# Three of the eight counts of the top-256 search move from VectorE to ScalarE as sums of signs

## The chip, the cores and the metric

One NeuronCore of a Trainium2 chip runs the whole program. The metric is the device time of one execution in microseconds (us), and of several executions the median. The five engines are PE (TensorE; its weight loads are listed apart as PEld), DVE (VectorE), ACT (ScalarE), POOL (GpSimd) and SP (SyncE). Each works through its own instructions in order, and they meet at semaphores only.

## The reference

One inference step of a one-layer decoder: a shared input projection, dilated window attention, sparse attention ("DSA"), cross-attention to a memory, an output projection. All data are float32. The change is in the sparse attention of the 4096 prompt tokens. Cut to what matters:

```python
dots  = einsum('nthd,nsd->ntsh', qi, ki) * 64 ** -0.5        # 8 indexer heads
score = einsum('ntsh,nth->nts', relu(dots), wi) * 8 ** -0.5  # one score a query and key
score = where(admissible, score, -inf)                       # causal
_, sel = top_k(score, 256)                                   # the 256 best keys of each query
s = einsum('ntkgd,ntjkd->ntkgj', qg, kg) * 64 ** -0.5        # 6 query heads, 2 key heads
p = softmax(where(sel_ok, s, -inf))
o = einsum('ntkgj,ntjkd->ntkgd', p, vg)
```

## The kernel before, in words

The program runs in stages one after another: memory projection, token projection, window attention, sparse attention (`attend_sparse`), two stages for the sampled tokens, output projection. Only `attend_sparse` is touched.

It takes the queries in 32 tiles of 128 (a query is a partition) and doesn't gather: for each tile it finds the cut that leaves 256 keys a query, turns that into a bias of 0 or -1e30 over all keys seen, and does full attention under this bias. L = 128 (t + 1) keys are seen by tile t. Keys come in chunks of 512, so tile t has t // 4 + 1 chunks.

All engines walk through the same hand-written order of **slots**. `n` counts tile and head (6 heads a tile), `g` the chunk; a slot is one (n, g). Tile t has 6 (t // 4 + 1) slots: 6 at first, 48 at the end. Three tiles are in work at once. In the slots of tile t:

- PE (L1548 to L1557) turns the exponentials of head n-2 (`turn`, L1527), makes the scores of head n (`scores`, L1501), its share of the indexer's products of tile t+2 (`index`, L1510), and then the products with the values (`values`, L1537). The last needs ACT's copy of the turned block (`pT_out`, L1576).
- ACT copies the turned block (L1576), stores a head's output (L1608), applies relu to the indexer's products (`relus`, L1585), then does a `statistic` if the slot has one, and then, in even chunks only, the exponentials of head n-1 (`exps`, L1568).
- DVE adds the bias to the scores and takes the minimum (`biased`, L1645), inverts a sum, adds up the indexer's relus (`add_index`, L1678), and then does a **part** of the search of tile t+1, if the slot has one.

Scores and indexer products share a ring of four PSUM banks: PE can start the fifth product only when DVE (`biased`) or ACT (`relus`) has emptied the first.

The search of a tile has 14 parts (`PARTS`), spread evenly over all slots but the last one of the tile before: part 0 is `centre` and part 1 is `begin`, for which ACT takes a sum and a sum of relus over the L scores (`statistic` 0 and 1, L1594 and L1598); parts 2 to 9 are `count` 0 to 7; then come `mask`, `next_eight`, `take` and `make_bias`. Part i stands in slot i (ns - 1) // 14 of the ns slots. A `count` is one pass over the tile's L scores that counts those above the guess (L1696) and then, but for the last count, a chain of small operations on columns (L1704 to L1719), each waiting for the one before, that narrows the bracket and makes the next guess. At the tile's end `finish` looks whether any query's count is still over 4 off 251.5; if so, DVE does a slow search with 24 more passes (L1761), and everything waits for it. `col` holds the columns: W and W+1 are minus and plus the guess, CNT the count. `G` receives the pass's elementwise result, which no one reads after counts 0 to 6.

Of the kernel before, what the change touches and what calls it, by code (L numbers as in the profile page):

```python
# [27 lines left out]
ALU = mybir.AluOpType  # L28
ACT = mybir.ActivationFunctionType
AX = mybir.AxisListType  # L30

P = 128
# [12 lines left out]
TOPK = 256  # L45
# [1236 lines left out]


AIM, COUNTS, SLOW_ROUNDS = 251.5, 8, 24
PARTS = COUNTS + 6
(SUM, POS, SD, MU, MU_, W, W_1, W_2, W_3, PEN, PEN_1, W2, W2_1, W2_2, W2_3, V, V_1, V_2, V_3, DEV, DS, DS_1, RS, ST, CNT,
 BAD, RMIN, RMAX, RANGE, MID, MARGIN, HI, LO, KTH, RK, FEW, MANY, T1, CUT, REST, FLOOR) = range(41)
SLOW_STEPS = 22 + 3 * SLOW_ROUNDS
STEPS = 73 + SLOW_STEPS


def attend_sparse(nc, ins, outs, scr):
# [15 lines left out]
    def tile_of(n):  # L1308
        return n // HEADS
# [25 lines left out]
    def parts_here(n, g):  # L1335
# [4 lines left out]
        s, ns = place[n, g]  # L1340
        return [i for i in range(PARTS) if i * (ns - 1) // PARTS == s]

# [17 lines left out]
    for n in range(NH + LOOK):  # L1360
        for g in range(slots_of(n)):
# [6 lines left out]
            if asks_here(n, g):  # L1368
                t = n // HEADS + 1
# [3 lines left out]
    with ExitStack() as ctx:  # L1373
# [11 lines left out]
        X = sb("X", [P, 2, SEQ])  # L1385
        Y = sb("Y", [P, SEQ])
        G = sb("G", [P, SEQ], BF16)
# [3 lines left out]
        bias = sb("bias", [P, 2, SEQ], BF16)  # L1391
# [5 lines left out]
        col = sb("col", [P, 48])  # L1397
        search = sb("search", [P, NT, 6])
        signs = sb("signs", [P, 16])
# [18 lines left out]
        step, stats, asked, told, picked = (sem(n) for n in ("step", "stats", "asked", "told", "picked"))  # L1418
# [141 lines left out]
        def _(act):  # L1560
# [27 lines left out]
            def statistic(t, i):  # L1588
                L = P * (t + 1)
                if i == 0:  # L1590
                    act.wait_ge(idx_added, first_sum[t + 1])
                    if t > 2:
                        act.wait_ge(picked, t - 2)
                    act.activation(G[:, 0:L], X[:, t % 2, 0:L], ACT.Copy, accum_out=col[:, SUM:SUM + 1])\  # L1594
                        .then_inc(stats, 1)
                else:
                    act.wait_ge(step, STEPS * (t - 2) + 1)
                    act.activation(G[:, 0:L], X[:, t % 2, 0:L], ACT.Relu, bias=col[:, MU:MU + 1],  # L1598
                                   accum_out=col[:, POS:POS + 1]).then_inc(stats, 1)

            def out(n):
                t, p = tile_of(n), n % 2
# [8 lines left out]
            for n in range(NH + LOOK):  # L1611
                for g in range(slots_of(n)):
                    if n >= LOOK and g < n_chunks(tile_of(n - LOOK)):
                        pT_out(n - LOOK, g)
                    if g == 0 and n > LOOK:
                        out(n - LOOK - 1)
                    for t, k in index_share(n, g):
                        relus(t, k)
                    for i in parts_here(n, g):
                        if i < 2:  # L1620
                            statistic(n // HEADS + 1, i)
                    if 1 <= n <= NH and g % 2 == 0 and g < n_chunks(tile_of(n - 1)):
                        exps(n - 1, g // 2)
# [3 lines left out]
        def _(dve):  # L1627
            def c(i, n=1):
                return col[:, i:i + n]
# [3 lines left out]
            def link(ins_):  # L1633
                done[0] += 1
                ins_.then_inc(step, 1)
                dve.wait_ge(step, done[0])
# [42 lines left out]

            def centre(t):  # L1680
                L = P * (t + 1)
                dve.wait_ge(stats, 2 * (t - 2) + 1)
                link(dve.tensor_scalar(c(MU, 2), signs[:, 0:2], c(SUM), 1.0 / L, ALU.mult, ALU.mult))

            def begin(t):
                L, x = P * (t + 1), X[:, t % 2, :]
                dve.wait_ge(stats, 2 * (t - 2) + 2)
                dve.tensor_tensor(x[:, L - P:L], x[:, L - P:L], causal[:, :], ALU.add)
                dve.tensor_copy(c(V + 2, 2), search[:, t, 4:6])
                link(dve.tensor_scalar(c(SD), c(POS), 2 * 1.2533141 / L, None, ALU.mult))  # L1690
                dve.scalar_tensor_tensor(c(V, 2), signs[:, 4:6], c(SD), c(MU, 2), ALU.mult, ALU.add)
                link(dve.scalar_tensor_tensor(c(W, 2), search[:, t, 0:2], c(SD), c(MU, 2), ALU.mult, ALU.add))

            def count(t, k):
                L = P * (t + 1)
                link(dve.tensor_scalar(G[:, 0:L], X[:, t % 2, 0:L], c(W + 1), None, ALU.is_gt, ALU.add,  # L1696
                                       accum_out=c(CNT)))
                if k == COUNTS - 1:
# [2 lines left out]
                    link(dve.tensor_scalar(c(BAD), c(DEV), 16.0, None, ALU.is_gt))  # L1701
                    dve.sem_inc(asked, 1)
                    return
                link(dve.scalar_tensor_tensor(c(W + 2, 2), c(CNT).to_broadcast([P, 2]), AIM, signs[:, 2:4],  # L1704
                                              ALU.subtract, ALU.mult))
                if k == 0:
                    dve.tensor_tensor(c(DEV), c(W + 2), c(SD), ALU.mult)
                link(dve.tensor_scalar(c(PEN, 2), c(W + 2, 2), 0.0, 1.0e30, ALU.is_lt, ALU.mult))
# [79 lines left out]
            def finish(t):  # L1788
# [14 lines left out]
                dve.sem_inc(picked, 1)  # L1803
                assert done[0] == STEPS * (t - 1), (done[0], t)

# [491 lines left out]
def shape_tables():  # L2297


    f = np.float32  # L2300
# [13 lines left out]
    u, t = np.arange(PAST + P)[None, :], (np.arange(NDEC) % TDEC)[:, None]  # L2314
# [6 lines left out]
    slope = math.sqrt(2.0 * math.pi) * np.exp(0.5 * z * z) / seen  # L2321
    search = np.stack([-z, z, -slope, slope, seen - AIM, np.full(SEQ, AIM)], axis=1)
    search = search.reshape(NT, P, 6).transpose(1, 0, 2).astype(f)
    signs = np.tile(np.concatenate([[-1, 1, 1, -1, 3, 5, 0, 0], TOPK - np.arange(1, 9)]), (P, 1)).astype(f)
    causal_s = np.where(np.arange(P)[None, :] <= t, 0.0, NEG).astype(f)
    pow2 = np.tile(2.0 ** -np.arange(ROUNDS + 1), (P, 1)).astype(f)
    ranks = np.tile(np.arange(1, 9), (P, 1)).astype(f)
# [57 lines left out]
```

## Time and profile before

| | us |
|---|---|
| median of 3 runs | 7709.02 (7690.98 to 7713.96) |
| the profiled execution, its own time | 7715.47 |
| its span, first to last instruction | 7713.8 |
| PE busy in it | 6263.9 (81%) |
| DVE busy | 4020.6 (52%) |
| ACT busy | 2709.8 (35%) |

The sparse attention runs from about 2576 to 6358 us of the span. The `finish` of tile t can be seen as a small conversion on DVE (L1792, 30 times, 2648.1 to 6029.0 us), and these instants cut the stage into the tiles: what lies between 5368.2 and 5549.7 us is the work in the slots of tile 28, with the search of tile 29. "Searched tile" below is the tile whose search runs. Three tiles, 23, 29 and 31, take the slow search in this execution.

In the profile a line shows an engine's busy time; "idle before" is the time in which that engine did nothing before these instructions, and the name behind the arrow is what ended it. PE's matmuls are pipelined, so its busy time is not its peak rate.

### The profile page before, as it was taken

The numbers are of one execution on the slowest core, as the hardware profiler recorded it, in microseconds if no ns is written. First come the engines' busy times: TensorE is split into PE (matmuls) and PEld (weight loads), VectorE is DVE, ScalarE is ACT, GpSimd is POOL, SyncE is SP. The second block draws the span as 40 slices with busy tenths as digits, with TensorE's granted clock in tenths as the row PEclk, the third lists the DMA queues.
The fourth block names the chain that finished last, engine by engine and source line by source line (L and its number), as shares of the span: only waits on it lengthen the run. The fifth ranks groups of instructions, "written<-read, shape, count | busy, mean of one in ns | idle before, by whom it ended". The sixth has DMA issues, their size and how long they took to land. (4 is left out here: it accounts for less than half of the span.)

```text
span 7713.8 us, 83525 instructions
## 1 busy us (share of the span) xinstructions
PE 6263.9 (81%) x27915; PEld 3719.1 (48%) x27915; DVE 4020.6 (52%) x9630; ACT 2709.8 (35%) x5872; POOL 113.3 (1%) x179
## 2 busy tenths in 40 slices
PE   6999999989999678898898828988738272859898
PEld 3444444446676445555555515555415151345344
DVE  1111111115555588887777787766887931210454
ACT  1222222214455445555555515555324130000232
POOL 0000000000000000000000000000000000000000
PEclk8999999999999899999999969999869675979899
DMA  2111111123000200000000000000000002020443
GB/s 113 48 47 48 48 48 48 48 64 104 29 34 27 77 20 15 10 11 10 10 10 6 6 5 6 6 10 6 3 0 4 0 5 66 1 71 14 155 156 123
DMA packets 261574, 291.90 MB, mean 38 GB/s; under 512 B 57684, under 2 KB 226644, under 8 KB 260180
## 3 DMA queue, kind: packets, MB, share of 16 engines
q1 hardware_dynamic: 226052, 238.26, 9.8%
q0 software_dynamic: 12368, 40.71, 1.4%
q10 hardware_dynamic: 22784, 8.40, 0.4%
q8 instruction: 184, 3.01, 0.2%
q14 instruction: 186, 1.52, 0.1%
HBM read 179.78 MB, written 109.60 MB: 38 GB/s over the span
## 5 line engine op out<-in xcount | busy, mean ns | idle before, releaser
L453 PE MATMUL t_zp<-t_w,t_xT 128*128 128x512 f32 (+1 forms) x3696 | 1443.3, 551 | 42.5 <-DVE t_w L406 42.5
L1510 PE MATMUL p_SC<-p_ikT,p_iq 128*128 128x512 f32 (+3 forms) x2272 | 1108.6, 593 | 349.0 <-DVE p_mc L1645 347.8
L1537 PEld LDWEIGHTS p_OP<-p_bv,p_PT 128*128 128x128 f32 x6336 | 869.9, 200 | 674.9 <-ACT p_PT L1576 378.0
L1537 PE MATMUL p_OP<-p_bv,p_PT 128*128 128x64 f32 x6336 | 859.0, 279 | 252.6 <-ACT p_PT L1576 252.5
L1501 PE MATMUL p_SC<-p_bkT,p_bq 128*128 128x512 f32 (+3 forms) x1728 | 876.2, 590 | 199.5 <-DVE p_mc L1645 199.2
L453 PEld LDWEIGHTS t_zp<-t_w,t_xT 128*128 128x128 f32 x3696 | 662.5, 192 | 778.5 <-issue 735.6
L1585 ACT ACTIVATE p_relu<-p_SC 128x512 f32<-128x512 f32 (+3 forms) x1136 | 634.8, 564 | 1100.5 <-PE p_SC L1510 975.6
L1510 PEld LDWEIGHTS p_SC<-p_ikT,p_iq 128*128 128x128 f32 x2272 | 434.8, 200 | 910.0 <-DVE p_mc L1645 480.4
L1645 DVE CUSTOM_DVE_ANT_0 p_S<-p_SC,p_bias 128x512 f32<-128x512 f32 (+3 forms) x864 | 554.2, 645 | 363.8 <-PE p_SC L1501 304.8
L1678 DVE SCALAR_TENSOR_TENSOR p_X<-p_relu,p_iw,p_X 128x1024 f32<-128x1024 f32 (+7 forms) x546 | 608.4, 1114 | 203.7 <-ACT p_relu L1585 197.4
L1576 ACT ACTIVATE p_PT<-p_TP 128x512 f32<-128x512 f32 (+3 forms) x864 | 480.8, 557 | 607.5 <-PE p_TP L1527 606.3
L1696 DVE TENSOR_SCALAR_CACHE_REDUCE p_G<-p_X,p_col 128x384 bf16<-128x384 f32 (+29 forms) x240 | 609.6, 2540 | 0.7
L288 ACT ACTIVATE t_z<-t_zp,t_rstd 128x512 f32<-128x512 f32 (+1 forms) x231 | 146.6, 635 | 1309.9 <-PE t_zp L453 1309.9
L1527 PE MATMUL p_TP<-p_ident,p_S 128*128 128x128 f32 x3168 | 528.2, 288 | 80.6 <-ACT p_S L1568 80.1
L1256 ACT ACTIVATE w_S<-w_S,w_o 128x256 f32<-128x256 f32 (+1 forms) x704 | 338.8, 482 | 416.7 <-DVE w_o L1222 416.7
L1568 ACT ACTIVATE p_S<-p_S,p_negm 128x1024 f32<-128x1024 f32 (+7 forms) x480 | 475.8, 991 | 21.5 <-DVE p_mjunk L1651 21.5
L2270 PE MATMUL f_zp<-f_w,f_mixT 128*128 128x512 f32 x1056 | 471.5, 606 | 0.0
L1527 PEld LDWEIGHTS p_TP<-p_ident,p_S 128*128 128x128 f32 x3168 | 403.2, 163 | 102.2 <-ACT p_S L1568 97.2
L1501 PEld LDWEIGHTS p_SC<-p_bkT,p_bq 128*128 128x128 f32 x1728 | 276.0, 201 | 209.9 <-DVE p_mc L1645 207.6
L1231 DVE COPY w_PT<-w_TP 128x512 f32<-128x512 f32 (+1 forms) x352 | 226.7, 644 | 263.2 <-PE w_TP L1166 263.0
L1184 PEld LDWEIGHTS w_OP<-w_v,w_PT 128*128 128x128 f32 x2052 | 250.6, 191 | 158.5 <-DVE w_PT L1231 158.5
L2270 PEld LDWEIGHTS f_zp<-f_w,f_mixT 128*128 128x128 f32 x1056 | 203.6, 195 | 245.4 <-issue 245.4
(274 smaller groups left out, 5814.7 us busy)
## 6 DMA issues: line engine op xcount, KB each, us to landing
scr_qkT<-t_qT SPq DMA_DIRECT2D x33, 960.0 KB, 3.7
scr_part<-w_o POOLq DMA_DIRECT2D x96, 198.0 KB, 2.2
f_part<-scr_part SPq DMA_DIRECT2D x32, 594.0 KB, 4.8
t_x<-in_x_prompt SPq DMA_DIRECT2D x32, 512.0 KB, 3.7
f_gate<-scr_gate SPq DMA_DIRECT2D x32, 512.0 KB, 7.6
f_x<-in_x_prompt SPq DMA_DIRECT2D x32, 512.0 KB, 3.7
out_y_p<-f_y POOLq DMA_DIRECT2D x32, 512.0 KB, 6.6
p_iq<-scr_qkT SPq DMA_DIRECT2D x120, 128.0 KB, 2.9
```

The source lines that it names most:

```text
L453: mm = pe.matmul(zp[(NZ * p + c) % 2][:, 0:n], xT[:, p, k, :], w[:, k, a:a + n], start=(k == 0), stop=(k == KD - 1))
L1501: pe.matmul(bank(ring["B", n, g])[:, 0:w], bq[:, t % 2, n % HEADS, :], bkT[:, 512 * g:512 * g + w], start=True, stop=True).then_inc(s_read ...
L1510: pe.matmul(bank(ring["I", t, k])[:, 0:w], iq[:, t % 2, h, :], ikT[:, 512 * c:512 * c + w], start=True, stop=True).then_inc(s_ready, 1)
L1527: mm = pe.transpose(TP[m % 2][:, b, :], S[:, n % 3, c0:c0 + P], ident[:, :])
L1537: mm = pe.matmul(OP[n % 2][:, 0:HD], PT[:, m % 2, b, :], bv[:, 4 * g + b, s * HD:(s + 1) * HD], start=(g == 0 and b == 0), stop=(last and ...
L1568: act.activation(S[:, n % 3, a:b], S[:, n % 3, a:b], ACT.Exp, scale=-1.0, bias=negm[:, p:p + 1], accum_out=lparts[:, p, big:big + 1]).then ...
L1576: act.activation(PT[:, m % 2, 0:nb, :], TP[m % 2][:, 0:nb, :], ACT.Copy).then_inc(pT_ready, 1)
L1585: act.activation(relu[:, j % 3, 512 * (c % 2):512 * (c % 2) + w], SC[r % 4][:, 0:w], ACT.Relu, scale=0.5)\
L1645: dve.tensor_tensor_reduce(S[:, n % 3, cols], SC[r % 4][:, 0:w], bias[:, t % 2, cols], -SCALE, -FAR, ALU.add, ALU.min, mc[:, p, g:g + 1]). ...
L1678: dve.scalar_tensor_tensor(x, r, w, x, ALU.mult, ALU.add).then_inc(idx_added, 1)
L1696: link(dve.tensor_scalar(G[:, 0:L], X[:, t % 2, 0:L], c(W + 1), None, ALU.is_gt, ALU.add, accum_out=c(CNT)))
L2270: mm = pe.matmul(zp[2 * p + i][:, :], mixT[:, p, k * P:(k + 1) * P], w[:, k, i * 512:(i + 1) * 512], start=(k == 0), stop=(k == KD - 1))
```

## The change

Counts 1, 3 and 5 are made by ACT: it sums sign(x - guess) over the L scores. With c scores above the guess this sum is 2c - L, so (sum - (2 * 251.5 - L)) * 0.5 is again c - 251.5. DVE does nothing in the part of such a count; it does the chain of that count (`narrow`) at the start of the next part, ahead of the next count. ACT's sign pass stands where its other statistics stand: behind the slot's relus and ahead of its exponentials. It waits for DVE's chain of the count before. DVE's chain waits for the sign pass.

```diff
+BY_SIGN = (1, 3, 5)
-STEPS = 73 + SLOW_STEPS
+STEPS = 73 - len(BY_SIGN) + SLOW_STEPS
+STATS = 2 + len(BY_SIGN)
...
-                else:
+                elif i == 1:
                     act.wait_ge(step, STEPS * (t - 2) + 1)
                     act.activation(G[:, 0:L], X[:, t % 2, 0:L], ACT.Relu, bias=col[:, MU:MU + 1],
                                    accum_out=col[:, POS:POS + 1]).then_inc(stats, 1)
+                else:
+                    k = i - 2
+                    act.wait_ge(step, STEPS * (t - 2) + 9 * k - sum(j < k for j in BY_SIGN))
+                    act.activation(G[:, 0:L], X[:, t % 2, 0:L], ACT.Sign, bias=col[:, W:W + 1],
+                                   accum_out=col[:, CNT:CNT + 1]).then_inc(stats, 1)
...
                     for i in parts_here(n, g):
-                        if i < 2:
+                        if i < 2 or i - 2 in BY_SIGN:
                             statistic(n // HEADS + 1, i)
...
             def count(t, k):
                 L = P * (t + 1)
+                if k in BY_SIGN:
+                    return
+                if k - 1 in BY_SIGN:
+                    narrow(t, k - 1)
                 link(dve.tensor_scalar(G[:, 0:L], X[:, t % 2, 0:L], c(W + 1), None, ALU.is_gt, ALU.add,
                                        accum_out=c(CNT)))
...
-                link(dve.scalar_tensor_tensor(c(W + 2, 2), c(CNT).to_broadcast([P, 2]), AIM, signs[:, 2:4],
-                                              ALU.subtract, ALU.mult))
+                narrow(t, k)
+
+            def narrow(t, k):
+                if k in BY_SIGN:
+                    dve.wait_ge(stats, STATS * (t - 2) + 3 + sum(j < k for j in BY_SIGN))
+                    link(dve.scalar_tensor_tensor(c(W + 2, 2), c(CNT).to_broadcast([P, 2]), 2 * AIM - P * (t + 1),
+                                                  signs[:, 6:8], ALU.subtract, ALU.mult))
+                else:
+                    link(dve.scalar_tensor_tensor(c(W + 2, 2), c(CNT).to_broadcast([P, 2]), AIM, signs[:, 2:4],
+                                                  ALU.subtract, ALU.mult))
                 if k == 0:
                     dve.tensor_tensor(c(DEV), c(W + 2), c(SD), ALU.mult)
...
-    signs = np.tile(np.concatenate([[-1, 1, 1, -1, 3, 5, 0, 0], TOPK - np.arange(1, 9)]), (P, 1)).astype(f)
+    signs = np.tile(np.concatenate([[-1, 1, 1, -1, 3, 5, 0.5, -0.5], TOPK - np.arange(1, 9)]), (P, 1)).astype(f)
```

The waits of `centre` and `begin` count in steps of `STATS` instead of 2; the rest of the chain is as it was.

## Rows read from the trace of the kernel before

**Rows 1.** The page's first part: engine, busy us (share), instructions.

```profile
PE 6263.9 (81%) x27915; PEld 3719.1 (48%) x27915; DVE 4020.6 (52%) x9630; ACT 2709.8 (35%) x5872; POOL 113.3 (1%) x179
```

**Rows 2.** Stretches: length, busy us (count) of PE, PEld, DVE, ACT, POOL; PEclk, DMA.

```profile
2576.00:3586.00 1010.00, 825.79 (x3660) 514.91 (x3661) 816.09 (x2486) 501.64 (x1054) 1.38 (x1) 0.92 0.09 24
3586.00:4434.00 848.00, 753.47 (x3604) 480.21 (x3603) 660.32 (x1450) 466.14 (x872) 0.00 (x0) 0.98 0.03 8
4717.00:5550.00 833.00, 738.55 (x3465) 471.77 (x3464) 602.77 (x1180) 442.68 (x807) 0.00 (x0) 0.95 0.02 7
```

**Rows 3.** The same: counts' stretch of tiles 12 and 29, rest of 29.

```profile
3164.60:3207.20 42.60, 35.18 (x156) 21.43 (x153) 39.44 (x110) 20.15 (x40) 0.00 (x0) 0.96 0.00 1
...
5398.30:5500.20 101.90, 86.58 (x391) 54.20 (x389) 77.82 (x155) 47.21 (x89) 0.00 (x0) 0.93 0.00 1
5500.20:5549.70 49.50, 48.09 (x251) 32.38 (x252) 39.00 (x66) 28.62 (x56) 0.00 (x0) 1.00 0.03 9
```

**Rows 4.** PE's waits, tiles 2 to 16: who, total us, times, longest us.

```profile
PE p_SC L1510 <- DVE p_mc L1645: 104.0, 58, 5.1
...
PE p_SC L1501 <- DVE p_mc L1645: 9.2, 9, 2.9
```

**Rows 5.** The same, 3586 to 4434 us (searched tiles 17 to 23).

```profile
PE p_SC L1510 <- DVE p_mc L1645: 49.7, 36, 3.0
PE p_OP L1537 <- ACT p_PT L1576: 23.2, 14, 2.2
...
PE p_SC L1501 <- DVE p_mc L1645: 4.1, 6, 1.0
```

**Rows 6.** The same, 4717 to 5550 us (searched tiles 25 to 29).

```profile
PE p_SC L1510 <- DVE p_mc L1645: 38.5, 24, 3.4
PE p_OP L1537 <- ACT p_PT L1576: 21.2, 10, 2.7
PE p_SC L1501 <- DVE p_mc L1645: 17.6, 17, 1.8
```

**Rows 7.** Groups by shape: counting pass at 3840 and 384 scores, ACT's relu sum.

```profile
L1696 DVE TENSOR_SCALAR_CACHE_REDUCE p_G<-p_X,p_col 128x3840 bf16<-128x3840 f32 x8 | 33.7, 4207 | 0.0
L1696 DVE TENSOR_SCALAR_CACHE_REDUCE p_G<-p_X,p_col 128x384 bf16<-128x384 f32 x8 | 4.9, 610 | 0.2
...
L1598 ACT ACTIVATE p_G<-p_X,p_col 128x3840 bf16<-128x3840 f32 x1 | 3.5, 3488 | 0.0
```

**Rows 8.** Timeline (start us, us): one count of searched tile 29, its chain.

```profile
5413.05 4.20 DVE L1696 TENSOR_SCALAR_CACHE_REDUCE p_G<-p_X,p_col 128x3840 bf16<-128x3840 f32 x1
...
5417.29 0.16 DVE L1704 SCALAR_TENSOR_TENSOR p_col<-p_col,p_signs 128x2 f32<-128x2 f32 x1
...
5418.99 0.69 DVE L1645 CUSTOM_DVE_ANT_0 p_S<-p_SC,p_bias 128x512 f32<-128x512 f32 x1
...
5419.75 1.12 PE L1510 MATMUL p_SC<-p_ikT,p_iq 128*128 128x512 f32 x2 [2.63 <-DVE p_mc L1645]
```

**Rows 9.** In order of time: ACT's relu sum of the same tile, who waits.

```profile
5385.52 3.49 ACT L1598 ACTIVATE p_G<-p_X,p_col 128x3840 bf16<-128x3840 f32 x1
5388.91 0.19 ACT L1598 ACTIVATION_READ_ACCUMULATOR p_G<-p_X,p_col 128x1 f32 x1
5389.00 0.59 ACT L1576 ACTIVATE p_PT<-p_TP 128x512 f32<-128x512 f32 x1
...
5389.64 1.10 PE L1537 MATMUL p_OP<-p_bv,p_PT 128*128 128x64 f32 x8 [1.71 <-ACT p_PT L1576]
...
5389.95 1.16 ACT L1568 ACTIVATE p_S<-p_S,p_negm 128x1024 f32<-128x1024 f32 x1
```

**Rows 10.** Busy time by stretch: 3.4 us, soon after that wait.

```profile
5391.20:5394.60 3.40, 3.40 (x5) 1.37 (x5) 1.38 (x3) 0.67 (x3) 0.00 (x0) 0.50 0.00 0
```

**Rows 11.** Groups of the whole span: costliest table load, and the slow search's passes.

```profile
L295 ACT ACT_TABLE_LOAD x32 | 41.1, 1283 | 0.6
...
L1761 DVE TENSOR_SCALAR_CACHE_REDUCE p_Y<-p_X,p_col 128x3840 bf16<-128x3840 f32 x24 | 101.1, 4212 | 0.8
```

More of the change, by code:

```diff
@@ L1681, in centre @@
                 L = P * (t + 1)
-                dve.wait_ge(stats, 2 * (t - 2) + 1)
+                dve.wait_ge(stats, STATS * (t - 2) + 1)
                 link(dve.tensor_scalar(c(MU, 2), signs[:, 0:2], c(SUM), 1.0 / L, ALU.mult, ALU.mult))
@@ L1686, in begin @@
                 L, x = P * (t + 1), X[:, t % 2, :]
-                dve.wait_ge(stats, 2 * (t - 2) + 2)
+                dve.wait_ge(stats, STATS * (t - 2) + 2)
                 dve.tensor_tensor(x[:, L - P:L], x[:, L - P:L], causal[:, :], ALU.add)
```

## The prediction

> **What bounds the kernel now.** I read the page's engine line first [rows 1]: PE is busy 81% of the span, DVE 52%, ACT 35%. That is an average over stages, and only sparse attention changes, so I next took busy time by stretch [rows 2]. In 3586 to 4434 us PE is busy 753 of 848 us and DVE 660; in 4717 to 5550 us PE 739 of 833 and DVE 603. PE sets the pace there with about 11% of idle time. In 2576 to 3586 us PE (826 of 1010) and DVE (816) are level. Where does PE idle? Each searched tile has a stretch with the eight counts and a rest [rows 3]. At searched tile 29 PE is idle 101.9 - 86.6 = 15.3 us in the counts' stretch and 1.4 us in the rest; at tile 12 it is idle 7.4 us of 42.6 there. So the counts are where time is lost. At tile 12 DVE is busy 39.4 of 42.6 us there, thus itself the bound; at tile 29 it has 24 us to spare, and PE waits for another reason: a DVE block that is longer than the ring of four banks can cover.
>
> Who ends PE's waits? Bank releases by DVE: 113 us in searched tiles 2 to 16 [rows 4], 54 us in tiles 17 to 23 [rows 5], 56 us in tiles 25 to 29 [rows 6]. And ACT's copy (L1576): 23.2 us in 14 waits [rows 5] and 21.2 us in 10 [rows 6]. Fourteen is twice 7 tiles, ten is twice 5: it is one wait for each of ACT's two statistics. This is the experiment that the old trace has already made: what a DVE pass costs PE, and what an ACT pass of the same length costs it.
>
> - A DVE count costs PE 53.8 / (7 x 8) = 0.96 us in tiles 17 to 23 and 56.1 / (5 x 8) = 1.40 us in 25 to 29. (Some of these waits belong to other parts, so it is an upper value.)
> - An ACT statistic costs PE 23.2 / 14 = 1.66 us and 21.2 / 10 = 2.12 us.
>
> Why the second is larger can be followed in [rows 9]: ACT's pass takes 3.49 us, then 0.19 us to read the sum; only then does the copy of the turned block start, and PE has waited 1.71 us for it. PE can go on for some 2.4 us (5385.52 to the beginning of the wait at 5387.93), since the values' product of the very next slot needs the copy. DVE's block is covered by the ring for longer: in [rows 8] the count starts at 5413.05 and PE's wait at 5419.75 - 2.63 = 5417.12, after 4.1 us.
>
> **The change part by part.**
>
> Removed on DVE: 3 of 8 passes a searched tile, 90 in all. A pass takes 610 ns at 384 scores and 4207 ns at 3840 [rows 7], which is 1.04 ns for each further score, plus 0.08 us for its read.
>
> Added on ACT: 90 sign passes of the form of L1598 (one input, a column as bias, a sum). I take its duration, 3488 ns at 3840 scores [rows 7], plus 0.19 us [rows 9]. So the work moved costs about the same on either engine.
>
> The Trainium skill speaks against such a move: its page "ScalarE: Activation LUTs", section "Rules for kernel authors", says to leave simple elementwise work to VectorE, which it calls up to about three times faster per element in bf16. The rows don't show this here (float32 scores, 4207 against 3488 ns). Were a DVE pass a third as long, the relief of term (a) below would be a third as well, -8 in place of -25, and the forecast would be 7774.
>
> Moved: the chain of counts 1, 3 and 5 (it keeps all its operations) now stands in front of the next count, and that count's own chain behind it. A chain takes 5418.99 - 5417.29 = 1.70 us [rows 8]. So three DVE blocks vanish in their slots and three grow by about 1.7 us: at tile 29 from 5.9 to 7.7 us. Nothing but the next count waits for the columns, so the delay by a part is free in itself; what waits for a longer block is `biased` of the next slot and through it the ring. No DMA is moved, and nothing passes SP's or POOL's queue.
>
> New waits: ACT waits for DVE's chain of the count before, and behind it on ACT stand exponentials, copies and relus. From searched tile 9 on, that chain is in an earlier slot (at least one slot back), so I cost it at nothing, covered by the slot between; in tiles 2 to 8 the sign pass of count 3 stands in the same slot as count 2, and ACT then waits through DVE's whole block. DVE's wait for the sign pass is satisfied a part earlier, but in tiles 2 to 4 two or three parts share a slot and DVE waits about a pass.
>
> The sum, against the profiled execution's span:
>
> (a) Searched tiles 2 to 16, where DVE is the bound during the counts. Removed passes: 3 x 15 with a mean of 0.61 + 0.93 + 0.08 = 1.62 us (1280 scores, the middle tile) = 73 us of DVE time. It can't be worth more than this, nor more than PE's 113 us of waits. Against it: three blocks a tile that outgrow the ring's cover of about 4 us (at tile 12, 1664 scores, the block is 1.9 + 0.1 + 1.7 = 3.7 us and grows to 5.4, about 1 us over the cover each), ACT's waits in the small tiles, and sign passes that begin to show from about tile 12. I take a third, **-25 us** (bounds -73 and +10).
>
> (b) Tiles 17 to 31, DVE's side. Three waits of 0.96 or 1.40 us a tile go, 15 tiles: 8 x 3 x 0.96 + 7 x 3 x 1.40 = -52 us. Three blocks a tile grow by 1.7 us; wherever PE waited already all of it shows: 45 x 1.7 = +77 us. But today's blocks follow each other before DVE has caught up, and after the change there are two parts' time between them; this gives back about a third of it, 25 us. Net **0 us** (bounds -52 and +25).
>
> (c) Tiles 17 to 31, ACT's side. 24 signs at 1.66 us and 21 at 2.12 us = 84 us. That mean is mostly of even chunks, where the exponentials (1.16 us for 1024 keys, [rows 9]) stand between the pass and the next copy. By the placing formula 19 of the 45 signs are in odd chunks, where they don't: 19 x 1.1 = -21 us. **+63 us** (bounds 30 and 84).
>
> (d) The clock. In the counts' stretch of tile 29 the granted clock is 0.93, in the rest 1.00 [rows 3]; shortly after the 1.71 us wait it is 0.50 for 3.4 us [rows 10], the lower of its two levels, 1.2 GHz. Such a dip costs PE about 1.7 us when it is busy. New waits of about 2 us will bring some; a few go with the removed ones. With some six more dips than now: **+10 us** (0 to 25).
>
> Sum: -25 + 0 + 63 + 10 = **+48 us**, span 7713.8 to 7762. The profiled execution (7715.5) was 6.5 us over the median; against the median 7709 I predict **7757 us**.
>
> **The rivals.**
>
> 1. Faster or slower is decided by whether DVE's relief carries further than the small tiles. For it: DVE is behind during nearly all counts up to tile 20 or so, and a PE that waits for ACT lets DVE catch up, so the two waits may not add. Then (a) gives -55, (b) -35, (c) +30: -60 us, 7649 us. It decides if signs cost PE under 1 us each. Against it: rows 9, and DVE's 24 idle us at tile 29. Chance 0.20.
>
> 2. They cancel: (a) -45, (b) -15, (c) 50, (d) 5: -5 us, 7704 us. Chance 0.20.
>
> 3. Slower by much more, with one mechanism: every grown block shows in full, since the ring covers only four banks however rested DVE is. (a) +5, (b) +25, (c) 75, (d) 20: +125 us, 7834 us. Chance 0.15.
>
> 4. Sign isn't in the activation table that holds the exponential. Then each of 90 passes brings two table loads of 1283 ns [rows 11]: 231 us, and ACT's later passes later still: 7990 us. Against: copy, relu and exponential share one table now, as sparse attention shows no load. Chance 0.03. The same page of the Trainium skill, section "Table sets: the hidden batching unit", gives about 2.7 us a switch, and names simple functions that are in every set, but not sign; by its figure this rival would cost 90 x 2 x 2.7 = 486 us, an estimate.
>
> 5. The change doesn't count as it says (a tie counts a half) and another tile falls into the slow search, or one escapes: 24 passes alone are 101 us [rows 11]. The sum of signs is exact in whole numbers and the same queries should stay, so chance 0.02, with 7860 us.
>
> **How the numbers follow.** The forecast has 0.40. The likeliest time is 7757, its own range 7733 to 7790. The range for 8 in 10 takes in the canceling case and most of rivals 1 and 3: 7665 to 7830. A measurement can tell about 0.3% (23 us) from no change: faster (under 7686) is rival 1, 0.20; same is rival 2, 0.20; slower is the rest, 0.60.
>
> **What would show each step.** In the profile after: L1696 with 150 passes, and 90 sign passes of 3.5 us at 3840 scores. PE's waits for L1576 in 4717 to 5550 us (shifted) go from 10 to about 25 in number and from 21 to about 50 us; if they stay under 35, (c) is wrong. PE's waits for DVE there stay near 56 us with fewer and longer ones (up to 5 us); far below that is rival 1, over 75 is rival 3. In searched tiles 2 to 16 the stretch gets shorter by about 25 us; if it doesn't, (a) is wrong. A table load in sparse attention is rival 4, a fourth slow search rival 5.

## The result and the profile after

| | before | after |
|---|---|---|
| median of 4 runs of each, us | 7710.48 (7690.98 to 7713.96) | 7817.05 (7814.29 to 7821.01) |
| the profiled execution, us | 7715.47 | 7817.83 |
| its span, us | 7713.8 | 7816.1 |
| mean granted clock | 0.913 | 0.906 |

The ratio after to before is 1.0144 (95%: 1.0126 to 1.0161). The change costs 106.6 us; the forecast was 48. The direction and the stated range were right, the size was not. One execution of `combined` below, of four, took 12017 us at a far lower granted clock (0.79) and is not counted.

The page of after begins with the engines (busy us, share, instructions), and the groups of the count pass and ACT's copy stand in its fifth part:

```profile
PE 6298.3 (81%) x27915; PEld 3742.8 (48%) x27915; DVE 3806.6 (49%) x9450; ACT 2892.1 (37%) x6052; POOL 113.2 (1%) x179
...
L1578 ACT ACTIVATE p_PT<-p_TP 128x512 f32<-128x512 f32 (+3 forms) x864 | 480.5, 556 | 609.3 <-PE p_TP L1529 608.1
...
L1707 DVE TENSOR_SCALAR_CACHE_REDUCE p_G<-p_X,p_col 128x384 bf16<-128x384 f32 (+29 forms) x150 | 381.5, 2544 | 3.3
```

Against [rows 1] DVE lost 214.0 us of work and ACT gained 182.3; the work did move as the diff says. PE is busy 34.4 us longer with the same 27915 matmuls, and the mean granted clock is lower (0.906 for 0.913): the first sign of what was missed. The lines of after lie a little lower in the file: scores L1503, index L1512, turn L1529, values L1539, exps L1570, copy L1578, relus L1587, the sign pass L1605, `biased` L1652, the count pass L1707, the chain of a sign count L1720 to L1738.

The instructions of the sign pass, and what ACT waited for ahead of them:

```profile
L1605 ACT ACTIVATE p_G<-p_X,p_col x90: 614/2157/3709, 2618.8 to 6095.7; 128x384 bf16<-128x384 f32 x3, 128x512 bf16<-128x512 f32 x3, 128x640 bf16<-128x640 f32 x3, 128x768 bf16<-128x768 f32 x3
...
  DVE p_col L1738: 68.4, 19
  DVE p_col L1733: 7.4, 9
...
  DVE p_col L1720: 4.4, 5
```

Ninety passes, in duration (ns) what the relu sum takes [rows 7]. ACT stood idle 68.4 us in 19 waits for DVE's chain, 60.7 us of it in searched tiles 2 to 16; DVE waited for the sign pass only 4.4 us (last line).

The stretches of [rows 2] again (tiles 2 to 16, 17 to 23, 25 to 29), in the same columns:

```profile
2576.00:3588.00 1012.00, 818.70 (x3658) 513.97 (x3659) 749.40 (x2395) 557.86 (x1143) 0.44 (x1) 0.92 0.09 24
3588.00:4488.00 900.00, 779.17 (x3603) 494.58 (x3602) 602.23 (x1409) 516.90 (x914) 0.00 (x0) 0.94 0.03 8
4772.00:5663.00 891.00, 761.19 (x3454) 484.21 (x3453) 547.10 (x1147) 488.52 (x835) 0.00 (x0) 0.92 0.02 6
```

The first is about as long as before. The second went from 848 to 900 us and its granted clock from 0.98 to 0.94; the third from 833 to 891 and from 0.95 to 0.92. PE's waits there (who waited for whom: total us, times, longest), first 3588 to 4488, then 4772 to 5663, to be laid beside [rows 5] and [rows 6]:

```profile
PE p_SC L1512 <- DVE p_mc L1652: 55.2, 24, 4.7
PE p_OP L1539 <- ACT p_PT L1578: 29.8, 25, 2.6
PE p_TP L1529 <- ACT p_S L1570: 26.7, 22, 3.2
PE p_SC L1503 <- DVE p_mc L1652: 8.5, 6, 2.3
...
PE p_OP L1539 <- ACT p_PT L1578: 38.9, 21, 2.7
PE p_SC L1512 <- DVE p_mc L1652: 36.0, 16, 4.8
PE p_TP L1529 <- ACT p_S L1570: 29.5, 22, 4.0
PE p_SC L1503 <- DVE p_mc L1652: 25.2, 10, 3.4
```

The waits for DVE are fewer and longer: 41 with at most 3.4 us became 26 with up to 4.8 in tiles 25 to 29, and their sum hardly moved (56.1 to 61.2 us).

**One ledger for all kernels.** I cut each trace at the ends of the searched tiles and summed PE's waits over 0.15 us by who ended them (without two waits of 130 and 164 us behind the slow searches of tiles 23 and 29, which every kernel has alike), and the **lost clock**: over a stretch, its time multiplied by one minus the granted share, unrounded. Waits and lost clock overlap a little (a low clock costs nothing while PE waits), so they need not add up to the difference of the durations.

| us | tiles 2-16 | 17-31 | of 17-31: waits for DVE | waits for ACT (copy and exps) | lost clock |
|---|---|---|---|---|---|
| before | 1009.1 | 2443.7 | 140.6 | 100.0 | 235.5 |
| after | 1013.0 | 2572.8 | 151.9 | 164.0 | 305.6 |
| difference | +3.9 | +129.1 | +11.3 | +64.0 | +70.1 |

Sparse attention is 133.0 us longer (3781.4 to 3914.4). Outside of it the profiled execution got 30 us shorter; nearly all of that lies in the output projection, 555.6 to 526.1 us, which the change does not touch. The two kernels run once more gave the same picture: 3781.7 and 3919.2 us in sparse attention, 548.3 and 516.6 in the output projection. Between the two profiles of one kernel the tiles 2 to 16 differed by up to 4 us and the lost clock of tiles 17 to 31 by up to 7.

### The profile page after: what moved, and what is told of

It is laid out like the page before. It is cut to its first block and busy times, and to the rows that moved or that the text cites. A ratio compares the mean times of both kernels' runs of the same rounds, so it can differ in the third digit from the quotient of the medians.

```text
span 7816.1 us, 83478 instructions
## 1 busy us (share of the span) xinstructions
PE 6298.3 (81%) x27915; PEld 3742.8 (48%) x27915; DVE 3806.6 (49%) x9450; ACT 2892.1 (37%) x6052; POOL 113.2 (1%) x179
## 5 line engine op out<-in xcount | busy, mean ns | idle before, releaser
L1512 PE MATMUL p_SC<-p_ikT,p_iq 128*128 128x512 f32 (+3 forms) x2272 | 1123.0, 602 | 282.8 <-DVE p_mc L1652 282.2
L1539 PEld LDWEIGHTS p_OP<-p_bv,p_PT 128*128 128x128 f32 x6336 | 875.0, 202 | 781.3 <-ACT p_PT L1578 457.7
L1539 PE MATMUL p_OP<-p_bv,p_PT 128*128 128x64 f32 x6336 | 872.5, 282 | 331.3 <-ACT p_PT L1578 331.1
L1503 PE MATMUL p_SC<-p_bkT,p_bq 128*128 128x512 f32 (+3 forms) x1728 | 891.0, 599 | 203.5 <-DVE p_mc L1652 203.5
L1587 ACT ACTIVATE p_relu<-p_SC 128x512 f32<-128x512 f32 (+3 forms) x1136 | 631.9, 564 | 1017.3 <-PE p_SC L1512 965.1
L1512 PEld LDWEIGHTS p_SC<-p_ikT,p_iq 128*128 128x128 f32 x2272 | 449.7, 205 | 838.4 <-issue 459.4
L1652 DVE CUSTOM_DVE_ANT_0 p_S<-p_SC,p_bias 128x512 f32<-128x512 f32 (+3 forms) x864 | 555.3, 646 | 577.3 <-PE p_SC L1503 512.8
L1578 ACT ACTIVATE p_PT<-p_TP 128x512 f32<-128x512 f32 (+3 forms) x864 | 480.5, 556 | 609.3 <-PE p_TP L1529 608.1
L1529 PE MATMUL p_TP<-p_ident,p_S 128*128 128x128 f32 x3168 | 534.4, 291 | 151.0 <-ACT p_S L1570 150.5
L1529 PEld LDWEIGHTS p_TP<-p_ident,p_S 128*128 128x128 f32 x3168 | 406.8, 164 | 173.8 <-ACT p_S L1570 169.4
L1570 ACT ACTIVATE p_S<-p_S,p_negm 128x1024 f32<-128x1024 f32 (+7 forms) x480 | 475.9, 992 | 12.9 <-DVE p_mjunk L1658 12.9
L1707 DVE TENSOR_SCALAR_CACHE_REDUCE p_G<-p_X,p_col 128x384 bf16<-128x384 f32 (+29 forms) x150 | 381.5, 2544 | 3.3
L1503 PEld LDWEIGHTS p_SC<-p_bkT,p_bq 128*128 128x128 f32 x1728 | 281.9, 205 | 209.0 <-DVE p_mc L1652 207.4
```

The lines of the kernel that those rows point to most:

```text
L1503: pe.matmul(bank(ring["B", n, g])[:, 0:w], bq[:, t % 2, n % HEADS, :], bkT[:, 512 * g:512 * g + w], start=True, stop=True).then_inc(s_read ...
L1512: pe.matmul(bank(ring["I", t, k])[:, 0:w], iq[:, t % 2, h, :], ikT[:, 512 * c:512 * c + w], start=True, stop=True).then_inc(s_ready, 1)
L1529: mm = pe.transpose(TP[m % 2][:, b, :], S[:, n % 3, c0:c0 + P], ident[:, :])
L1539: mm = pe.matmul(OP[n % 2][:, 0:HD], PT[:, m % 2, b, :], bv[:, 4 * g + b, s * HD:(s + 1) * HD], start=(g == 0 and b == 0), stop=(last and ...
L1570: act.activation(S[:, n % 3, a:b], S[:, n % 3, a:b], ACT.Exp, scale=-1.0, bias=negm[:, p:p + 1], accum_out=lparts[:, p, big:big + 1]).then ...
L1578: act.activation(PT[:, m % 2, 0:nb, :], TP[m % 2][:, 0:nb, :], ACT.Copy).then_inc(pT_ready, 1)
```

## Experiments

Theory A: ACT's new passes cost the time. They hold up the copy and the exponentials that PE needs; this is term (c), the largest of my sum. Theory B: the grown DVE blocks cost it. A chain that now stands in front of the next pass makes a block that the ring can't cover, PE waits long, and its clock falls behind the wait. A smaller question, C: in the small tiles ACT's wait for the chain and the exponentials behind it eat DVE's relief.

**Each half of the change alone.** `late_chain` leaves all eight counts on DVE and moves only the chains of counts 1, 3 and 5 ahead of the next pass (the diff is against after):

```diff
-                if k in BY_SIGN:
-                    return
                 if k - 1 in BY_SIGN:
                     narrow(t, k - 1)
...
+                if k in BY_SIGN:
+                    return
                 narrow(t, k)
```

> Before, with one part of the change: DVE still makes all eight counts itself, but the chains of counts 1, 3 and 5 stand in front of the next count. No ACT pass is added. Theory A (the loss comes from the passes on ACT): three DVE blocks a tile get 1.7 us shorter and three 1.7 us longer, which nearly cancels: 0 to +15 us against the kernel before. Theory B (the grown DVE blocks outrun the four banks): PE's waits for DVE in searched tiles 17 to 31 grow, +50 us or more.

Measured: 7769.38 us, ratio 1.0085 (1.0067 to 1.0103), **+66 us** against the 7703.42 of before beside it.

`extra_sign` is before with three sign passes added on ACT; their results go unused, and DVE does all that it did:

```diff
+                else:
+                    k = i - 2
+                    act.wait_ge(stats, STATS * (t - 2) + 2 + k // 2)
+                    act.wait_ge(step, STEPS * (t - 2) + 3)
+                    act.activation(GE[:, 0:L], X[:, t % 2, 0:L], ACT.Sign, bias=col[:, MU:MU + 1],
+                                   accum_out=col[:, 41:42]).then_inc(stats, 1)
```

> Before, with three sign passes of full length added on ACT in the slots of parts 3, 5 and 7, their sums unused; DVE's search is as before, all eight counts. The passes wait only for the start of the search, long past. This is ACT's cost by itself, without DVE's relief. Theory A: +150 us or more, over half of it in searched tiles 17 to 31, as waits of PE for ACT's copy and for the exponentials and as lower clock. Theory B: 63 to 80 us, as the forecast had it for ACT's side.

Measured: 7733.07 us, 1.0039 (1.0024 to 1.0053), **+30 us**, less than either theory had given it.

`extra_sign_wait` is the same, but the extra pass waits for DVE's chain of the count before, as the real sign pass does:

```diff
-                    act.wait_ge(step, STEPS * (t - 2) + 3)
+                    act.wait_ge(step, STEPS * (t - 2) + 9 * k)
```

> As extra_sign, but each sign pass also waits for DVE's chain of the count before, as in the change. If it is this wait that ate the relief in the small tiles, searched tiles 2 to 8 get longer by 20 us or more against extra_sign, shown as ACT waiting for DVE ahead of the sign pass, and tiles 17 to 31 don't change by over 5 us. If the wait is covered (as forecast), both are within 8 us of each other.

Measured: 7745.39 us, 1.0056 (1.0036 to 1.0075), +42 us.

The larger of the two effects is thus the one that I had counted at nothing net. The ledger, tiles 17 to 31: `late_chain` 2493.7 us (+50), `extra_sign` 2480.6 (+37). PE's waits of `late_chain` in tiles 17 to 23 (3591.9 to 4483.4), then 25 to 29 (4765.3 to 5605.9), and the busy time of the first stretch:

```profile
PE p_SC L1512 <- DVE p_mc L1652: 57.6, 29, 4.7
...
PE p_SC L1512 <- DVE p_mc L1652: 37.6, 18, 5.1
PE p_SC L1503 <- DVE p_mc L1652: 25.5, 11, 3.4
...
3591.90:4483.40 891.50, 785.30 (x3609) 501.36 (x3608) 663.08 (x1452) 467.00 (x872) 0.00 (x0) 0.93 0.03 8
```

DVE's busy time is that of before (663 to 660 us), but the clock is 0.93 instead of 0.98, with no ACT pass added at all. In tiles 17 to 22 this kernel is 38.6 us longer than before, its waits for DVE only 12.6 us, its lost clock 32.4 us. Theory B has its mark there. Over all of tiles 17 to 31 the moved chains alone brought 19 us of waits for DVE and 46 us of lost clock. The two halves don't add up to the change: 50 + 37 = 87 us against 129.

**Where the exponentials stand.** `exps_first` is after with ACT's statistic behind the exponentials of the slot:

```diff
-                    for i in parts_here(n, g):
-                        if i < 2 or i - 2 in BY_SIGN:
-                            statistic(n // HEADS + 1, i)
                     if 1 <= n <= NH and g % 2 == 0 and g < n_chunks(tile_of(n - 1)):
                         exps(n - 1, g // 2)
+                    for i in parts_here(n, g):
+                        if i < 2 or i - 2 in BY_SIGN:
+                            statistic(n // HEADS + 1, i)
```

> The changed kernel, with ACT's statistics and sign passes behind the slot's exponentials rather than ahead of them. Theory A': PE's waits for the exponentials (150 us in the changed kernel against 80 before) are sign passes that hold them up; they fall back to 90 us or less, and the kernel gets 40 us or more faster than the changed one. If the exponentials are late for another reason (DVE's minimum comes late), these waits stay over 130 us and the time stays within 15 us of the changed kernel's.

Measured: 7756.89 us, 1.0071 (1.0052 to 1.0089), 60 us faster than after. PE's waits in tiles 2 to 16, first of after (2576 to 3588), then of `exps_first` (2573.3 to 3551.8):

```profile
PE p_TP L1529 <- ACT p_S L1570: 94.3, 45, 7.5
PE p_OP L1539 <- ACT p_PT L1578: 46.9, 33, 5.1
PE p_SC L1512 <- DVE p_mc L1652: 40.1, 31, 2.7
```

```profile
PE p_OP L1539 <- ACT p_PT L1578: 63.2, 39, 5.3
PE p_SC L1512 <- DVE p_mc L1652: 54.4, 45, 2.7
PE p_TP L1529 <- ACT p_S L1570: 30.0, 40, 1.2
```

The wait for exponentials falls from 94.3 to 30.0 us and none is over 1.2 us; some of it comes back as waits for copies and for DVE. These tiles take 978.5 us instead of 1013.0. This is the larger part of the answer to question C. The pair above gives the rest: in tiles 2 to 8 `extra_sign_wait` takes 376.9 us and `extra_sign` 369.6, with 57.8 and 38.9 us of waits for exponentials. ACT's wait for the chain is not hidden from PE there: PE's waits for ACT in these tiles rise from 43.7 to 82.4 us. But its waits for DVE fall from 55.9 to 19.3 us at the same time, and so the price is 7 us, not the 20 or more that I had set as the mark.

`before_exps_first` is the same edit on before. 

> The kernel before, with ACT's two statistics behind the slot's exponentials. It has 60 passes on ACT instead of 150. If the gain of exps_first (60 us against the changed kernel) is the sign passes no longer holding up exponentials, little is to be had here: 0 to -20 us against the kernel before. If it is more than -40, exps_first says nothing of the sign passes.

Measured: 7694.26 us, 0.9991 (0.9981 to 1.0001), as expected. With two statistics a tile the order hardly matters; it matters with five.

**Theory B from the other side.** `chain_between` is after, but where the next part is at least two slots away, the chain of a sign count stands in the slot between, behind `biased`, and not in the next pass's block. It does the same work, sign passes and waits of ACT included:

```diff
+                    for k in chains_here(n, g):
+                        narrow(n // HEADS + 1, k)
                     for i in parts_here(n, g):
                         part(n // HEADS + 1, i)
...
-                if k - 1 in BY_SIGN:
+                if k - 1 in BY_SIGN and not chain_alone(t, k + 1):
```

> The changed kernel, but DVE does the chain of a sign count in the slot right after the sign pass, as a block of its own of 1.7 us, wherever two parts are two slots or more apart (from searched tile 13 on mostly); no DVE block is longer than before. Theory B (grown blocks, and the clock that their long waits bring down): nearly all of late_chain's 66 us goes, so about 60 us faster than the changed kernel (7755 us), lost clock in searched tiles 17 to 31 falls from 165 us-equivalents by 40 or more. Theory C (in those tiles it is the sign pass, standing alone in a slot, that costs): 20 us faster at most.

Measured: 7692.2 us, 0.9991 (0.9982 to 1.0001): **125 us faster than after**, twice the 60 us expected, and level with before. (In sparse attention it is 9.3 us behind before, 3790.7 to 3781.4 us; a shorter output projection makes up for it.) The waits and the busy time in tiles 17 to 23 (3581.9 to 4433.5):

```profile
PE p_OP L1550 <- ACT p_PT L1589: 32.7, 28, 2.2
PE p_SC L1523 <- DVE p_mc L1663: 31.0, 24, 3.0
PE p_TP L1540 <- ACT p_S L1581: 26.6, 22, 3.2
PE p_SC L1514 <- DVE p_mc L1663: 2.3, 4, 0.6
...
3581.90:4433.50 851.60, 758.49 (x3608) 483.14 (x3607) 600.35 (x1411) 516.12 (x914) 0.00 (x0) 0.97 0.03 8
```

Beside after's 900 us: the waits for ACT are the same (59.3 and 56.5 us), those for DVE fall from 63.7 to 33.3 us, the clock goes from 0.94 to 0.97. In the ledger tiles 17 to 31 take 2458.2 us, 114.6 less than after; waits for DVE 85.5 (-66.4), waits for ACT 164.2 (unchanged), lost clock 249.3 (-56.3). So forty-five chains of 1.7 us, moved by one slot, are worth 115 us. Theory A falls as the main cause: every sign pass is still there. What is left over before is +14.5 us: 64 us more of waits for ACT, 55 us less of waits for DVE, 14 us more of lost clock. In `late_chain` the grown blocks cost 50 us only. There the same move also shortens three other blocks of each tile, which it doesn't here; that this makes the difference is likely, but no run shows it. Beside `extra_sign`, which has the sign passes and all eight counts on DVE too, `chain_between` is 22 us shorter in these tiles (2458.2 to 2480.5): taking 45 passes off DVE is worth little where PE sets the pace.

**Shorter blocks without any sign.** `dve_halves` is before, but from searched tile 17 on each count is made in two half passes in consecutive slots, with one small addition more:

```diff
+            def first_half(t, k):
+                link(dve.tensor_scalar(G[:, 0:H], X[:, t % 2, 0:H], c(W + 1), None, ALU.is_gt, ALU.add,
+                                       accum_out=c(CNT2)))
...
-                link(dve.tensor_scalar(G[:, 0:L], X[:, t % 2, 0:L], c(W + 1), None, ALU.is_gt, ALU.add,
+                link(dve.tensor_scalar(G[:, H:L], X[:, t % 2, H:L], c(W + 1), None, ALU.is_gt, ALU.add,
                                        accum_out=c(CNT)))
+                link(dve.tensor_tensor(c(CNT), c(CNT), c(CNT2), ALU.add))
```

> The kernel before, with each of DVE's counts from searched tile 17 on split in two passes over half the scores, in two slots one after the other; ACT as before. No DVE block is then over about 4 us, the cover of the four banks. If it is the length of a DVE block that makes PE wait and the clock fall, DVE waits in tiles 17 to 31 fall from 140 us to under 60, and the time is 60 to 110 us below the kernel before, although DVE does more. If it is DVE's total that counts, it gets slower by 10 to 30 us.

Measured: 7615.52 us, 0.9897 (0.9879 to 0.9914), **-86 us** against before, with more DVE work, not less. Tiles 25 to 29 (4690.8 to 5467.7), waits and busy time:

```profile
PE p_SC L1524 <- DVE p_mc L1659: 23.0, 31, 1.7
PE p_OP L1551 <- ACT p_PT L1590: 21.2, 10, 2.7
...
4690.80:5467.70 776.90, 713.58 (x3458) 457.01 (x3457) 614.14 (x1299) 441.70 (x806) 0.00 (x0) 0.98 0.02 7
```

DVE is busy 614 us where it was 603 [rows 2], yet the stretch is 777 instead of 833 us: the longest wait for DVE is 1.7 us instead of 3.4, their sum 24.5 instead of 56.1, the clock 0.98 instead of 0.95. In the ledger of tiles 17 to 31: -95 us, beside -56 of waits for DVE and -43 of lost clock. The waits for DVE fell to 84 us, not to the 60 expected.

`sign_halves` does the same to ACT's pass in after:

```diff
-                    act.activation(G[:, 0:L], X[:, t % 2, 0:L], ACT.Sign, bias=col[:, W:W + 1],
-                                   accum_out=col[:, CNT:CNT + 1]).then_inc(stats, 1)
+                    act.activation(G[:, a:b], X[:, t % 2, a:b], ACT.Sign, bias=col[:, W:W + 1],
+                                   accum_out=col[:, out_:out_ + 1]).then_inc(stats, 1)
```

> The changed kernel, with each sign pass split in two over two slots (from about searched tile 13 on; before that, two passes in one slot), chains still in front of the next count. Mechanism of term (c), that PE outlives an ACT pass of up to about 2.4 us: a half pass of at most 2 us is covered, so the waits for ACT's copy in tiles 17 to 31 fall from 108 us to about the 66 us of before, while the DVE waits of the grown blocks stay near 152 us; time 30 to 60 us under the changed kernel. If copy waits stay over 95 us, the cover is not what decides.

Measured: 7810.09 us, 1.0139 (1.0122 to 1.0156), only 7 us under after: a miss. In tiles 17 to 31 it did bring 39 us, with the waits for ACT down from 164 to 134 (those for the copy from 108 to 89, not to the 66 expected); but in tiles 2 to 16 it costs 18 us, 11 of them in tiles 2 to 8, where both halves share a slot, and the output projection took 18 us longer than in after (544.4 to 526.1), which I can't explain. It supports the cover of term (c) in part: a shorter ACT pass holds PE up less, but much less than in proportion.

**The parts that pay, together.** `small_exps_first` uses sign counts in searched tiles 2 to 16 only, where DVE is the bound, with the exponentials ahead; from tile 17 on the search is that of before. 

```diff
+def by_sign(t):
+    return BY_SIGN if 2 <= t <= 16 else ()
```

> Sign counts only for searched tiles 2 to 16, where DVE is the bound, and statistics behind the exponentials; from tile 17 on DVE counts and narrows as before. In exps_first those tiles took 978 us against 1009 before. If the tiles are independent: 30 us faster than the kernel before, 7675 us. If the small tiles' gain is eaten by clock elsewhere, within 10 us of before.

Measured: 7632.52 us, 0.9922 (0.9905 to 0.9939), a gain of 69 us where 30 were expected. In the profiles sparse attention is 51 us shorter than in before: 32 in tiles 2 to 16, as expected, and 19 in tiles 17 to 31, where some 8 came with the order of ACT's work alone (`before_exps_first`). The output projection is 33 us shorter. With the statistics behind the exponentials on both sides, the sign counts bring 29 us in tiles 2 to 16 (1006.0 to 976.9). `combined` adds the chain in a slot of its own and the DVE halves from tile 17 on.

> Three findings in one kernel: sign counts for searched tiles 2 to 16 with statistics behind the exponentials, their chains in a slot of their own where parts are two slots apart, and DVE's counts in halves from tile 17 on. If the gains add by tile: small_exps_first had 977 us for tiles 2 to 16 (before 1009) and dve_halves 2348 for tiles 17 to 31 (before 2444): 3325 against 3453, and the output projection as in small_exps_first: 7550 us, 150 below the kernel before. If they don't add: over 7590 us.

Measured: **7560.35 us, 0.9817 (0.9798 to 0.9837)** against 7701.6 of before beside it. It beats both kernels, and the gains add by tile as expected. Its sparse attention takes 3637.7 us, 143.7 less than before.

**The two kernels once more:**

> The kernel before once more, for a second profile: the stretch of sparse attention within 5 us of 3781 us, PE's waits and the lost clock within 5 us, the output projection at 555 us if the 29 us by which it is shorter in the changed kernel belong to the kernel, or anywhere between 526 and 556 us if it changes from run to run.

> The changed kernel once more, for a second profile: sparse attention within 5 us of 3914 us, lost clock in searched tiles 17 to 31 within 10 us of 306, the output projection at 526 us if that belongs to the kernel.

Measured, one execution of each: 7708.69 and 7816.37 us. Sparse attention repeats within 5 us in both. The output projection was 7 to 10 us off its first value in each, in the same direction.

## Why the prediction was right or wrong

**Durations and counts: right.** 150 count passes, 90 sign passes, no table load in sparse attention, the same three slow searches. Rivals 4 and 5 are out.

**(c), ACT's side: right as waits, in mechanism only in part.** Forecast +63 us, measured +64.0 us of PE's waits for ACT (100.0 to 164.0). I had put it all on the copy, 10 waits to about 25 and 21 to about 50 us in tiles 25 to 29; it became 21 waits and 38.9 us, and the rest came as waits for exponentials, 17.0 to 29.5 us. As time it was too much: the sign passes alone made these tiles 37 us longer (`extra_sign`), since they replaced waits for DVE (56.1 to 35.5 us in tiles 25 to 29, with DVE's work unchanged). A PE that waits for ACT lets DVE catch up, as rival 1 said. In after DVE has no pass in the slots where ACT has one, and the waits behind its grown blocks stand elsewhere; that they add for this reason is a reading of the sums, which no run tests.

**(b), DVE's side: right as waits, blind to their length.** I took -52 for the removed blocks, +77 less 25 for the grown ones. `chain_between` splits the sum: from before to it -55 us (140.6 to 85.5), and +66 (85.5 to 151.9) for the grown blocks. Net +11 instead of 0. The -55 can't be put down to the removed passes alone, though: in `extra_sign` DVE keeps all its passes, and its waits fall by 44 us (140.6 to 96.9) nevertheless, because PE waits for ACT instead. And I looked at the total of the waits only. Here is one grown block of searched tile 29 in after, with start and length in us; DVE runs without a gap from 5535.68 to 5543.33, 7.65 us as forecast:

```profile
5535.68 0.16 DVE L1720 SCALAR_TENSOR_TENSOR p_col<-p_col,p_signs 128x2 f32<-128x2 f32 x1
...
5537.38 4.21 DVE L1707 TENSOR_SCALAR_CACHE_REDUCE p_G<-p_X,p_col 128x3840 bf16<-128x3840 f32 x1
...
5543.08 0.22 DVE L1738 SCALAR_TENSOR_TENSOR p_col<-p_col,p_signs 128x2 f32<-128x2 f32 x1
5543.33 0.69 DVE L1652 CUSTOM_DVE_ANT_0 p_S<-p_SC,p_bias 128x512 f32<-128x512 f32 x1
...
5544.09 2.08 PE L1512 MATMUL p_SC<-p_ikT,p_iq 128*128 128x512 f32 x2 [4.83 <-DVE p_mc L1652]
```

And the two stretches of 3.4 us behind the wait:

```profile
5544.40:5547.80 3.40, 3.40 (x8) 1.80 (x8) 1.21 (x5) 1.28 (x3) 0.00 (x0) 0.59 0.00 0
5547.80:5551.20 3.40, 3.40 (x18) 2.23 (x17) 2.37 (x7) 2.35 (x3) 0.00 (x0) 1.00 0.02 5
```

The wait is 4.83 us where that of [rows 8] was 2.63, and right after it the mean granted clock is 0.59: two matmuls that take 1.02 us at full clock a few us later (5547.85) take 2.08. In the first stretch PE, without a gap, gets through 8 matmuls, in the second through 18 (of unlike sizes).

**(d), the clock: this step failed.** Forecast +10 us (0 to 25), measured +70.1 us of lost clock in tiles 17 to 31, and this is where most of the missing time is. I had seen the dip behind a wait [rows 10] and priced it at 1.7 us; what I got wrong is the number, "some six more dips": 70.1 us are 41 dips of that price. In tiles 17 to 22 and 25 to 29 together there are:

| | waits of PE over 2 us | of these over 3 us | stretches at a lowered clock | their time, us |
|---|---|---|---|---|
| before | 26 | 2 | 30 | 112.6 |
| after | 47 | 22 | 50 | 225.2 |
| `late_chain` | 38 | 14 | 42 | 191.1 |
| `extra_sign` | 31 | 10 | 36 | 153.6 |
| `chain_between` | 27 | 11 | 31 | 140.0 |
| `dve_halves` | 8 | 1 | 16 | 61.4 |

In after the clock fell during or soon behind each of the 22 waits over 3 us; of the 25 of 2 to 3 us this is so for 19, of the 19 waits of 1.5 to 2 us for 10. Also 16 of its 50 low stretches were twice as long as the others (6.8 and 3.4 us), against 3 of 30 in before. Turning many short waits into fewer long ones, which I had costed at nothing because the sum stays, thus went with twice the time at a lowered clock. The number of waits over 3 us does not sort the kernels: `chain_between` has 11 of them and hardly more low stretches than before, and `late_chain` has but 4 in tiles 17 to 22 and still 23 low stretches there, with 12 of its 14 waits of 2 to 3 us followed by one. The number over 2 us does: 8, 26, 27, 31, 38 and 47 waits go with 16, 30, 31, 36, 42 and 50 low stretches, and the other kernels lie close by (`combined` 7 with 10, `sign_halves` 43 with 42). It is a mark that goes with the loss in these kernels and no more. What is shown is that the place of the chains and the length of the passes set both the waits and the lost clock. I had a stretch in the old trace with the wait and the dip side by side, and should have priced a wait with its dip, not the two apart.

**(a), the small tiles: wrong, ACT's waits had no price.** Forecast -25, measured +3.9 us. PE's waits for DVE fell by 73.8 us (114.8 to 41.0). That this is near the 73 us of the removed passes shows nothing: in `extra_sign_wait`, where DVE keeps them all, these waits fall to 42.7 us too. They were exchanged for waits for ACT, +84.4 us (exponentials +47.9, copy +36.5); the lost clock moved by 3.5 us only. The step that failed is that the sum named "ACT's waits in the small tiles" and gave them no price. In tiles 2 to 8 PE's waits for ACT grew by 48 us. ACT itself stood idle there for 49.6 us in 11 waits for the chain; the prediction saw those of count 3, but in tiles 2 to 4 count 5 shares its slot with count 4 as well. In tiles 9 to 16, where I had called ACT's wait covered, it was 17 us in 10 waits, so that was nearly right; but the pass ahead of the exponentials and copies made PE's waits for ACT grow by 36 us there. `exps_first` gives 34.5 us back in tiles 2 to 16 with one order changed.

**Sum, tiles 17 to 31:** +11 + 64 + 70 = 145 against +129 measured; the overlap of waits and low clock would take the rest. With +4 for the small tiles sparse attention is +133; less 30 us outside it is the +102.4 of the profiled executions. The total lands near rival 3's +125, but not by rival 3: the grown blocks' waits (+11 net) were smaller than its +25, and its clock (+20) was too small as well. Rival 1 was right that the waits for DVE shrink when PE waits for ACT, and wrong that this makes the kernel faster; rival 2's cancelling didn't happen. That the error stayed at 59 us is in part luck: the shorter output projection, which no step of the sum had, hid 30 us of it.

**What stays open.** The output projection, whose code is the same in all kernels, took 555.6 us in before and 526.1 in after, 550.2 in `dve_halves`, 517.6 in `chain_between` and 522.3 in `small_exps_first`; a repeat of the same kernel moved it by 7 to 10 us. In the profiled pair its granted clock was 0.955 and 0.974. What sorts the values is whether ACT has sign passes: in the five profiles without them (before twice, `before_exps_first`, `late_chain`, `dve_halves`) it took 548 to 556 us, in the nine with them 517 to 546. So the shorter projection may belong to the change, by a way that no run shows. It takes 30 us off the 133 of sparse attention, and the totals of all kernels carry it or not; differences in sparse attention are the safer ones. How much of a long wait's price is the clock alone can't be separated either: no run here has these waits without the dips.

## What to carry to other kernels

When work moves to another engine, look at the longest uninterrupted block that is left on the old one: here three chains of 1.7 us a tile that grew a block past the cover of a ring of four banks cost 115 us beside the sign passes (50 us without them), and halving the blocks won 86 us with more work than before. Put such a chain in a slot of its own, split long passes, and let a long pass of ACT stand behind the operation that PE needs next. Count PE's waits by length as well as by sum, and price a long one with the low clock that follows it.

## What the runs showed of the hardware

- Lost clock rose and fell together with PE's longer waits, by about as much. In tiles 17 to 31 the change adds 75 us of waits and 70 us of lost clock; `chain_between` takes 66 and 56 us away, `dve_halves` 56 and 43. In the clock records of before and after it is either 1.0 or 0.5 (2.4 or 1.2 GHz), nothing between. The Trainium skill's page "TensorE: Matmul & The Clock Gate", section "A second HAM failure mode: psum-queue depth-cycling", tells of a kernel whose short idle times between groups of matmuls made the clock go back and forth between its two levels; this case agrees, with 30 low stretches in before and 50 in after over the same eleven tiles.
- Work added to an engine that isn't the bound can make a part of the kernel faster. `extra_sign` only adds 24 passes on ACT in searched tiles 9 to 16, and these tiles took 629.5 us, not 642.9 (638.8 in the second profile of before), with the lost clock at 13.7 us instead of 34.1 (29.0). PE's waits for DVE were 15.8 us less there, those for ACT 18.6 more.
- Sign brought no table load: none stands in sparse attention in after, with 90 sign passes between exponentials, copies and relus.
